# Two trunk layers: half of the modulation sums move to GpSimd, the norms are folded and their token tiles skewed, and a dummy gather and scatter are dropped

## The diff under test

Thirteen of the 24 modulation units are summed by GpSimd, which has a counter of its own (`ada_used`) for the release of the slots that it reads, and the order of the parts in the ring is new. The sum of such a unit is made of a scaling and an addition for each 128x512 piece, 15 operations or so for a unit, where VectorE uses one fused operation for each piece. In the first three norms VectorE only writes z = (y - mean) / deviation into `x_t`; the norm's scale and shift are folded with the modulation into two small vectors (`fold`), which ScalarE applies after the turn, and GpSimd makes the whole x for the residual (`whole_x`). The two token tiles are taken one after the other: the products of tile 0 come first, its norm runs beside the products of tile 1, and its turn stands in the middle of a product. ScalarE loads its square root table ahead of the norm. The empty scatter of the first expert and the empty gather of the last are left out, with the memsets that they needed.

```diff
+POOL_ADA = (6, 7, 8, 9, 10, 12, 14, 16, 18, 20, 21, 22, 23)
+REC_ITEMS = [(0, 0), (1, 0), (0, 1), (1, 1)] + [(u, t) for u in range(2, 8) for t in range(NT)]
...
+        def released(i):
+            return (ada_used, POOL_COUNT[i]) if pooled(RAW[i]) else (raw_used, DVE_COUNT[i])
...
-                    sp.wait_ge(raw_used, i - SLOTS + 1)
+                    sp.wait_ge(*released(i - SLOTS))
...
+            def whole_x(stage, out, rows, turned):
+                pool.wait_ge(ln_rows, 32 * (stage + 1))
+                for t in range(NT):
+                    pool.wait_ge(*turned[t])
+                    step(pool.tensor_tensor(out[:, t, :], x_t[:, t, :], rows[0], ALU.mult))
+                    settled()
+                    pool.tensor_tensor(out[:, t, :], out[:, t, :], rows[1], ALU.add).then_inc(x_whole, 1)
...
+            def ada_unit(a):
...
+                for h in range(2):
+                    i = RAW_AT[("ada", a), h]
+                    pool.wait_ge(raw_filled[i % SLOTS], 16 * (i // SLOTS + 1))
...
+                    for k in range(4):
+                        kk = 4 * h + k
+                        step(pool.tensor_scalar(w[:, k, :] if kk else dst, w[:, k, :], ccol[:, kk:kk + 1], None, ALU.mult))
...
+                    for k in range(4):
+                        if h or k:
+                            settled()
+                            ins = pool.tensor_tensor(dst, dst, w[:, k, :], ALU.add)
...
+                    ins.then_inc(ada_used, 1)
...
-            for u in range(2):
-                for t in range(NT):
-                    product(Y_B[2 * t + u], ("wo", u), t).then_inc(y_full, 1)
-            turn_x_and_start(1, ("gate", 0)).then_inc(gate_full, 1)
+            for u in range(2):
+                product(Y_B[u], ("wo", u), 0).then_inc(y_full, 1)
+            product(Y_B[2], ("wo", 0), 1).then_inc(y_full, 1)
+            half_product(Y_B[3], ("wo", 1), 1, 0)
+            turn_x(1, [0])
+            half_product(Y_B[3], ("wo", 1), 1, 1).then_inc(y_full, 1)
...
+            gate(0, 0)
+            half_product(UP_B, ("up", 0), 0, 0)
+            pe.wait_ge(ada_cols_read, 10)
+            turn_x(1, [1])
+            half_product(UP_B, ("up", 0), 0, 1).then_inc(up_full, 1)
...
-            down(len(FGROUPS) - 1, 1)
-            turn_x_and_start(2, ("rec", 0)).then_inc(pair_full, 1)
+            down(last_g, 0)
+            pe.wait_ge(pair_free, PAIR_AT["gate_row1"] + 2)
+            up(last_g, 1)
+            turn_h(last_g, 1)
+            turn_x(2, [0])
+            down(last_g, 1)
...
+            def fold(stage, layer, vec):
+                dve.wait_ge(ada_cols_read, layer * ADA_UNITS + 2 * vec + 4)
+                sources = modc[:, layer, (vec + 1) * KD:(vec + 2) * KD], modc[:, layer, vec * KD:(vec + 1) * KD]
+                step(dve.tensor_tensor(modf[:, stage, 0, :], lnc[:, 0, stage, :], sources[0], ALU.mult))
+                step(dve.tensor_tensor(modf[:, stage, 1, :], lnc[:, 1, stage, :], sources[0], ALU.mult))
+                settled()
+                dve.tensor_tensor(modf[:, stage, 1, :], modf[:, stage, 1, :], sources[1], ALU.add).then_inc(mod_folded, 1)
...
-                    step(dve.scalar_tensor_tensor(out=y_t[:, t, :], in0=y_t[:, t, :], scalar=st[:, 12:13], in1=g_row,
-                                                  op0=ALU.subtract, op1=ALU.mult))
...
-                    dve.scalar_tensor_tensor(out=x_t[:, t, :], in0=y_t[:, t, :], scalar=st[:, 15:16], in1=b_row,
-                                             op0=ALU.mult, op1=ALU.add).then_inc(x_ready, 1)
+            def normalized(stage, t):
...
+                dve.tensor_scalar(x_t[:, t, :], y_t[:, t, :], st[:, 12:13], st[:, 15:16], ALU.subtract, ALU.mult)\
+                   .then_inc(z_ready, 1)
...
+                        scatters = pr * 2 + (r - 1 if p == 0 else r)
+                        scattering = p or pr * 2 + r > 0
+                        gathering = p or pr * 2 + r < NE - 1
...
-                        gather(pr * 2 + (r + 1), 1)
+                        if gathering:
+                            pe.wait_ge(me["ue_ready"], pr * 4 + (2 * r + 3))
+                            gather(pr * 2 + (r + 1), 1)
```

More of the change, by code:

```diff
@@ L79, with plan_parts, both, pooled @@
 PI_F = float(np.float32(3.1415925))
[L82 to L90, removed]
 def parts_of(unit):
     return 1 if unit == ("down", len(FGROUPS) - 1) else 2
-RAW = [(u, h) for u in plan_stream() for h in range(parts_of(u))]
+def plan_parts():
+    def both(*unit):
+        return [(unit, h) for h in range(parts_of(unit))]
+    pooled = iter([(("ada", a), h) for a in POOL_ADA for h in range(2)])
+    last_g = len(FGROUPS) - 1
+    s = [r for j in range(4) for r in both("ada", j)]
+    for u in range(6):
+        s += both("qkv", u)
+        if u < 2:
+            s += both("ada", 4 + u)
+        s.append(next(pooled))
+    s += [next(pooled), next(pooled)] + both("wo", 0) + both("wo", 1)
+    for g in range(len(FGROUPS)):
+        s += both("gate", g)
+        if g < last_g:
+            s.append(next(pooled))
+        s += both("up", g)
+        if g < last_g:
+            s += both("ada", 11 + 2 * g)
+        s += both("down", g)
+        if g < last_g:
+            s.append(next(pooled))
+    for u in range(8):
+        s += both("rec", u) + [next(pooled)]
+    return s + both("rwo", 0) + both("rwo", 1)
+def pooled(part):
+    return part[0][0] == "ada" and part[0][1] in POOL_ADA
+RAW = plan_parts()
 RAW_AT = {r: i for i, r in enumerate(RAW)}
+POOL_COUNT = [sum(pooled(r) for r in RAW[:i + 1]) for i in range(len(RAW))]
+DVE_COUNT = [i + 1 - n for i, n in enumerate(POOL_COUNT)]
+POOLED = POOL_COUNT[-1]
+assert POOLED == 2 * len(POOL_ADA)
 SPLIT = [r for r in RAW if r[0][0] != "ada"]
@@ new lines, in _ @@
+            pool.wait_ge(c_ready, 1)
+            for a in POOL_ADA:
+                if a == 10:
+                    whole_x(0, x_t, early_rows, [(pair_full, PAIR_AT["mod1"] + 2 * (t + 1)) for t in range(NT)])
+                if a == 20:
+                    whole_x(1, x_t, early_rows, ((pair_full, PAIR_AT["mod2a"] + 2), (pair_full, PAIR_AT["mod2b"] + 2)))
+                if a == 23:
+                    pool.wait_ge(gcum_ready, 1)
+                    pool.iota(iota[:], pattern=[[1, 2 * CAP]], base=0, channel_multiplier=0,
+                              allow_small_or_imprecise_dtypes=True).then_inc(iota_ready, 1)
+                ada_unit(a)
@@ L544, in _ @@
+            whole_x(2, x_last, late_rows, [(z_ready, NT * 2 + t + 1) for t in range(NT)])
         @block.scalar
@@ L601, in split_left, with modulate_folded @@
                                    ACT.Copy).then_inc(l_hi_ready, 1)
-            def modulate(layer, vec, split=True, stage=None):
-                act.wait_ge(ada_cols_read, ADA_UNITS * layer + 2 * (vec + 2))
-                for t in range(NT):
[L609 to L614, removed]
+            def modulate_folded(stage, t, split=True):
+                act.wait_ge(mod_folded, stage + 1)
+                for half in range(2):
+                    split_left(t, half, lambda k: dict(func=ACT.Identity, scale=modf[:, stage, 0, k:k + 1],
+                                                       bias=modf[:, stage, 1, k:k + 1]), split)
             def empty(dst, func=ACT.Copy, **kw):
@@ L625, in load_ln_rows, with sqrt_table @@
             def load_ln_rows(layer, sub):
-                act.dma_start(g_row, ln_g[layer, sub, :].partition_broadcast(P)).then_inc(ln_rows, 16)
-                act.dma_start(b_row, ln_b[layer, sub, :].partition_broadcast(P)).then_inc(ln_rows, 16)
+                rows = late_rows if layer else early_rows
+                act.dma_start(rows[0], ln_g[layer, sub, :].partition_broadcast(P)).then_inc(ln_rows, 16)
+                act.dma_start(rows[1], ln_b[layer, sub, :].partition_broadcast(P)).then_inc(ln_rows, 16)
+            def sqrt_table():
+                act.activation(warm[:], ones[:, 0:1], ACT.Sqrt)
             def deviation(stage, t):
@@ L632, in deviation @@
                 act.activation(stat[:, t, 14:15], stat[:, t, 13:14], ACT.Sqrt).then_inc(std_ready, 1)
-            modulate(0, 0)
+            splits.ahead(("qkv", 0), 0)
+            act.wait_ge(ada_cols_read, 4)
+            for t in range(NT):
+                for half in range(2):
+                    split_left(t, half, lambda k: dict(func=ACT.Identity, scale=modc[:, 0, KD + k:KD + k + 1],
+                                                       bias=modc[:, 0, k:k + 1]))
             splits.ahead(("qkv", 0), 2)
@@ L684, in _ @@
                     act.activation(probs_f[:, (h - 1) % 2, :], TURN_B[:, 0:3 * P], ACT.Copy).then_inc(turn_free, 1)
[L685 to L691, removed]
+            load_ln_rows(0, 0)
+            splits.ahead(("wo", 1), 0)
+            sqrt_table()
+            splits.ahead(("wo", 1), 1)
+            deviation(0, 0)
+            splits.ahead(("wo", 1), 2)
+            modulate_folded(0, 0)
+            splits.ahead(("wo", 1), 4)
```

(161 more changed lines are left out.)

344 lines of the change are left out of this document (197 added, 147 removed).

## The computation

```python
mods = einsum('bd,ldm->lbm', silu(c), ada_w) + ada_b[:, None, :]        # 2 layers x 6 vectors of 1024
for i in range(2):
    shift_m, scale_m, gate_m, shift_f, scale_f, gate_f = split(mods[i], 6)
    u = x * (1 + scale_m) + shift_m
    y = moba_mixer(u, positions, attn_w_in, attn_w_out) if i == 0 else \
        hgrn2_mixer(u, rec_w_in, lb_logits, i, norm_w, rec_w_out)
    x = layer_norm(ALPHA * x + (1 + gate_m) * y, ln_g[i, 0], ln_b[i, 0])
    u = x * (1 + scale_f) + shift_f
    y = swiglu(u, w_gate, w_up, w_down) if i == 0 else moe_swiglu(u, router_w, w_gate, w_up, w_down)
    x = layer_norm(ALPHA * x + (1 + gate_f) * y, ln_g[i, 1], ln_b[i, 1])
# moe_swiglu: top 2 of 8 experts, y += combine[:, e] * swiglu(t) for each expert e
```

## Where the time went without the edit

| | |
|---|---|
| median of 3 runs | 1652.53 us (1652.18 to 1652.66) |
| profiled execution: time, span | 1658.6 us, 1656.8 us |
| granted TensorE clock, mean | 0.96 |
| busy: PE, PEld, DVE, ACT, POOL | 1517.8, 1255.1, 1327.9, 1002.1, 3.6 us |
| moved from and to memory | 482.63 MB, mean 291 GB/s |

### Its profile

How to read it: one execution, slowest core, us unless ns; L and a number is a source line. 1 busy time by engine, 2 the same in 40 slices (tenths; PEclk the granted TensorE clock), 3 DMA queues, 4 the chain that set the end, 5 groups by cost and what they waited for, 6 DMA issues and landing times.

```text
span 1656.8 us, 17574 instructions
## 1 busy us (share of the span) xinstructions
PE 1517.8 (92%) x7077; PEld 1255.1 (76%) x7077; DVE 1327.9 (80%) x1215; ACT 1002.1 (60%) x912; POOL 3.6 (0%) x33
## 2 busy tenths in 40 slices
PE   2896799999798788999999999999999999999994
PEld 2675678888576567888888888888888888888883
DVE  6885677776866575988988988988988988988985
ACT  1544334433437335777777677777777777777772
POOL 0000000000000000000000000000000000000000
PEclk9998799999899787999999999999999999999997
DMA  9882388887454143999999999999999999999980
GB/s 352 293 321 75 127 287 286 293 278 278 152 203 155 74 137 133 361 353 353 362 360 348 361 364 348 363 359 351 363 355 353 362 362 351 369 352 354 368 306 28
DMA packets 162813, 482.63 MB, mean 291 GB/s; under 512 B 8812, under 2 KB 10892, under 8 KB 162724
## 3 DMA queue, kind: packets, MB, share of 16 engines
q1 hardware_dynamic: 159972, 476.15, 78.7%
q10 hardware_dynamic: 2752, 5.28, 0.9%
HBM read 480.35 MB, written 1.05 MB: 291 GB/s over the span
## 4 chain that ended last, share of the span: by engine, by line
PE 77%; DVE 13%; ACT 5%; issue 3%; DMA 1%; SPq 0%; DVEq 0%; ACTq 0%
PE bank L884 23%; PE bank L886 23%; PE bank L885 23%; DVE w_lo L1369 4%; DVE y_t L1389 3%; PE bank L932 2%; ACT w_hi L569 1%; PE bank L1204 1%; ACT big_a L594 1%; ACT w_hi L561 1%; DMA raw<-in_ada_w 1%; PE bank L1210 0%; PE bank L1211 0%; DVE x_t L1482 0%; PE bank L1183 0%
## 5 line engine op out<-in xcount | busy, mean ns | idle before, releaser
L1369 DVE TENSOR_TENSOR w_lo<-raw,w_hi 128x2048 fp32r<-128x2048 f32 (+1 forms) x407 | 916.0, 2279 | 135.6 <-ACT w_hi L561 102.6
L561 ACT ACTIVATE w_hi<-raw 128x2048 fp32r<-128x2048 f32 x336 | 640.1, 1920 | 174.1 <-PE bank L886 174.1
L884 PE MATMUL bank<-w_hi,l_hi 128*128 128x512 f32 (+1 forms) x1376 | 548.2, 398 | 16.1 <-DVE w_lo L1369 9.4
L886 PE MATMUL bank<-w_hi,l_lo 128*128 128x512 f32 (+1 forms) x1376 | 538.7, 392 | 0.0
L885 PE MATMUL bank<-w_lo,l_hi 128*128 128x512 f32 (+1 forms) x1376 | 538.3, 391 | 0.0
L884 PEld LDWEIGHTS bank<-w_hi,l_hi 128*128 128x128 f32 x1376 | 263.0, 191 | 70.8 <-issue 12.2
L886 PEld LDWEIGHTS bank<-w_hi,l_lo 128*128 128x128 f32 x1376 | 262.2, 191 | 55.5
L885 PEld LDWEIGHTS bank<-w_lo,l_hi 128*128 128x128 f32 x1376 | 263.1, 191 | 51.9 <-issue 0.2
L884 PE MATMUL bank<-w_hi,hf_hi 128*128 128x512 f32 x536 | 210.7, 393 | 0.4
L885 PE MATMUL bank<-w_lo,hf_hi 128*128 128x512 f32 x536 | 208.8, 390 | 0.0
L886 PE MATMUL bank<-w_hi,hf_lo 128*128 128x512 f32 x536 | 208.8, 390 | 0.0
(11 more groups left out here) (215 smaller groups left out, 788.3 us busy)
## 6 DMA issues: line engine op xcount, KB each, us to landing
raw<-in_moe_w_gate SPq DMA_DIRECT2D x112, 1024.0 KB, 7.1
raw<-in_moe_w_up SPq DMA_DIRECT2D x112, 1024.0 KB, 7.2
raw<-in_moe_w_down SPq DMA_DIRECT2D x112, 1024.0 KB, 7.2
raw<-in_ada_w SPq DMA_DIRECT2D x48, 1024.0 KB, 6.2
raw<-in_rec_w_in SPq DMA_DIRECT2D x16, 1024.0 KB, 6.6
raw<-in_attn_w_in SPq DMA_DIRECT2D x12, 1024.0 KB, 6.2
raw<-in_ffn_w_down SPq DMA_DIRECT2D x11, 1024.0 KB, 4.8
raw<-in_ffn_w_gate SPq DMA_DIRECT2D x10, 1024.0 KB, 5.1
```

The lines of the kernel that those rows point to most:

```text
L561: act.activation(w_hi[:, m % SPLITS, :], raw[:, raw_i % SLOTS, :], ACT.Copy).then_inc(hi_ready, 1)
L884: pe.matmul(dst, hi, w_hi_k, start=start, stop=False)
L886: return pe.matmul(dst, lo, w_hi_k, start=False, stop=stop)
L1369: dve.tensor_tensor(w_lo[:, m % SPLITS, 0:n], raw[:, raw_i % SLOTS, 0:n], w_hi[:, m % SPLITS, 0:n].bitcast(F32), ALU.subtract).then_inc(ra ...
```

## A guess before measuring

The prediction took TensorE to bound the kernel, its idle time in the trunk being what can be won: 18 + 7 + 5 + 2 - 2 = 30 us off 1652.5 gives 1622 us, 8 times in 10 between 1600 and 1642 us.

## On the chip

Change in run time: +6.4%.

The changed kernel takes 1759.29 us (median of 4 runs, 1755.76 to 1760.98) where the kernel before takes 1652.6 us beside it: the ratio is 1.0639, with a 95% interval of 1.0617 to 1.0661. It is slower by 107 us; 30 us less had been forecast.

A forecast was written before the change was run, and what follows sets the result against it.

The forecast's parts named there:

- GpSimd holds two of the six slots longer: Modulation sums moved to GpSimd: longer-held slots and possible slowing of VectorE where both read, 2 us taken off the gain.
- The prediction's own rival: Recurrent layer: GpSimd's sums over 10 us a part, slots free late, TensorE starves some 35 us, 1658 us; slower 0.10.
- 78 us of sums: Thirteen units' modulation sums leaving VectorE: 78 us of its time, nearly all under TensorE's work, counted as 2 us gain.
- the norms' gain: Three trunk norms: 27 us of TensorE idle, two thirds expected back, 18 us, and 7 us more from the clock.
- The dropped gather and scatter: Experts: empty gather (16 products) and scatter (8) on TensorE's path, 0.213 us each, worth 5 us.
- The clock's part: After TensorE's gaps at the norms the granted clock is low and work loses time; 7 us expected back.

## Looking back

### Why the prediction was wrong

The main cause of the measured outcome is the thirteen modulation units on GpSimd, and of these mostly the ring slots that they hold. The prediction took 2 us off for "GpSimd holds two of the six slots longer" and for its reads beside VectorE. With all sums back on VectorE and everything else as changed the kernel took 1696.6 us instead of 1759.3, so this term was 63 us. With GpSimd's operations kept on a buffer of its own, the sums left out and the slots free at once, it took 1708.4 us (one run): the hold alone is 51 us. The waits that show it are the load queue's for GpSimd, 350.6 us in 24 waits, and ScalarE's for landing weights: 111 us in the trunk with the slots held, 33.6 without, all of it at the very start, against 4.4 before the change.

The first step that failed is this term: held slots and shared reads stood in the sum at 2 us, without a time by piece behind them. A part costs VectorE 4 x 0.752 = 3 us and GpSimd 15 us; by an estimate from the 354 GB/s among the experts, which make a load of 1 MB every 3 us, that is the time of five loads, 26 times in the trunk, and GpSimd's waits for TensorE (58.1 us in nine) can lengthen the hold; how much of the 51 us is theirs was not tested. The prediction's own rival had the mechanism and a price near the measured one, over 10 us for a part, but only for the recurrent layer, at 35 us, and with a small chance. The hold cost 7 us there and 30 us ahead of the attention (174.7 us to its first product, 145.2 with the slots free), where the DMA engines had been busy for 0.85 to 0.90 of the time in the kernel before (42 to 125 us). Every kernel that holds slots reaches the attention at 174.6 to 177.8 us, every other one at 142.2 to 145.2.

VectorE was freed of 78 us of sums, and the prediction was right that this is worth little, as they lay under TensorE's work: with these sums left out altogether and no slot held the kernel took 1686.8 us (one run), 10 us less than with all of them on VectorE, where 2 had been counted.

The second step that failed is the order of the dense layer, of which the prediction said nothing. It put this part of the change at nothing, without a reason. VectorE reads a finished unit behind a low part that can only be made once TensorE is done with a buffer, while TensorE waits for that read before it goes on: about 4.5 us in every group, and a granted clock of 0.92 in the mean of that stretch, against 0.99 before. Moving that read alone ahead of the two low parts took the kernel with all sums on VectorE from 1696.6 to 1664.2 us, and the change itself from 1759.3 to 1745.4. It is the second cause, worth 32 us by itself and 14 beside the held slots.

The third is the size of the norms' gain, 18 us of idle time and 7 us of clock. With all sums on VectorE and the read moved, the kernel still took 1664.2 us, 9 more than the 1654.9 before it, though 30 less had been forecast for norms, clock and dropped products together. Tiles that are taken one after the other did shorten the first norm: the stretch from the attention to the first hidden tile fell by 1 to 5 us in six of the seven kernels with them, and by 10 in the other, in traces whose whole spans can differ by as much. At the other two nothing is to be seen: with the thirteen sums left out and no slot held, those stretches took 129.5 and 84.8 us, where 130.0 and 83.4 us were before. Part of the reason stands in the chain that ended last, at the second norm of the changed kernel (start us, us, what):

```profile
506.28 1.21 DVE y_t L1601 x2
507.51 1.24 DVE y_t L1614
508.77 1.30 DVE stat L1621 x2
510.49 4.40 DVE w_lo L1511 x2
515.00 0.82 DVE x_t L1632
515.87 0.68 PE bank L1049 x4
```

Between the statistics of a tile and its last operation VectorE makes two low parts, 4.4 us, while TensorE needs the tile. The skewed norm hides one tile's arithmetic behind products and puts other work of VectorE in its place on the chain; waits for the normed x were 21.1 us before and are still 11.3 us. That this is all of it was not tested.

The dropped gather and scatter came out right: 5 us forecast, 4.8 us measured between the first gather and the end, and 4 to 5 us in every kernel that was run. A part of that is luck, since the forecast took 0.213 us for each of the gather's sixteen products, 3.4 us, and such a gather took 1.78 us. The clock's part was right in principle, that a stop of TensorE costs more than its own length: in the dense layer a product took 144.76 / 616 = 0.235 us of busy time at a granted clock of 0.92, and 155.53 / 770 = 0.202 at full clock once the read was moved.

Where the remaining 9 us between 1664.2 and 1654.9 us come from (with all sums on VectorE and the read moved) is open in part. In the traces 8 us lie between the dense layer and the recurrence, 138.1 against 130.0 us. With the sums of the thirteen units left out and no slot held, the same stretch took 129.5 us, which points at the four units, where there had been two, that VectorE now sums there; no run took this apart. How the 22 us that GpSimd's operations cost without a held slot divide between VectorE's longer operations and sums that come late stays open as well; the chain of that kernel runs through GpSimd's operations for some 19 us ahead of the recurrence, into the product that needs the sum, so late sums have a part in them.

### What to carry to other kernels

A buffer of a ring with one order belongs to its slowest reader: before work moves to a slower engine, multiply that engine's time for a piece by the pieces in a slot, and compare it with the time between two loads, not with how idle the engine is. Add what the slow engine itself waits for while it keeps the slot. If the work must move, letting the slow engine read from a place that is not in the ring would avoid the hold; that was not tried here. And wherever an engine's read lets another go on, look at what stands ahead of it in its own order: an operation there that needs the other engine makes the two take turns.

### What the runs showed of the hardware

VectorE's low part, which reads two tensors in SBUF, is held up by GpSimd's reads and not by its fills: 2289 ns beside 728 fills, 2667 ns in the mean in the first 800 us of the changed kernel, and when GpSimd makes the whole x at the start of the experts, four in a row take 4.33 us each. The chain of the changed kernel there, and GpSimd in the same stretch:

```profile
745.32 17.33 DVE w_lo L1511 x4
```

```profile
747.33 4.33 POOL L583 TENSOR_TENSOR tok<-tok,big_a 128x1024 f32<-128x1024 f32 x1
751.63 4.45 POOL L581 TENSOR_TENSOR tok<-x_t,tok 128x1024 f32<-128x1024 f32 x1
756.16 4.33 POOL L583 TENSOR_TENSOR tok<-tok,big_a 128x1024 f32<-128x1024 f32 x1
```

Both engines step at the same 4.3 to 4.5 us, each longer than at its shortest (2.29 us for VectorE's low part beside fills; 2.36 and 2.34 us for the shortest multiplication and addition of this shape by GpSimd). The Trainium skill, page "SBUF — State Buffer", section "Who interferes with whom", says that a VectorE instruction with two SBUF inputs contends with a GpSimd instruction that reads SBUF and not with one that only writes it; the fills and the reads of these runs agree.

On 128x512, GpSimd's scaling by a column took 1.56 us at the least and its two-input addition 1.26 us: the operation with one tensor was the slower one.
